# When POOL starts the additions of the first channel group during the bit search of a Conformer, sparse-attention and MoE block

### What is the reference?

```python
hn = rmsnorm(h, norm_mix_g[l])
proj = hn @ w_in[l]
glu_val, glu_gate, q, k, v, qi, ki, wi = jnp.split(proj, cuts, axis=-1)
u = glu_val * jax.nn.sigmoid(glu_gate)
u = causal_depthwise_conv(u, conv_w[l], conv_b[l])
...
s_h = jax.nn.relu(jnp.einsum('bqhd,bsd->bqhs', qib, ki).astype(jnp.float32))
s_idx = jnp.einsum('bqhs,bqh->bqs', s_h, wib.astype(jnp.float32))
s_idx = jnp.where(adm, s_idx, -jnp.inf)
_, sel = lax.top_k(s_idx, k_sel)
...
h = h + jnp.concatenate([u, a], axis=-1) @ w_out[l]
h = h + moe_ffn(rmsnorm(h, norm_ffn_g[l]), ...)
return rmsnorm(h, norm_final_g)
```

### What does the change do?

POOL waits, ahead of the addition of product k, not only for that product but also until the bound of pass k + 9 has been announced, that is, for the start of the pass that follows the one behind which ScalarE made the product. This holds for k = 1 to 22; later additions have no such wait. Nothing else differs.

```diff
             def add_products():
                 for k in range(1, TAPS):
                     pool.wait_ge(s_cpr, k + 1)
+                    if k + FIRST_PRODUCT_TALLY + 1 <= 32:
+                        pool.wait_ge(s_try, k + FIRST_PRODUCT_TALLY + 1)
                     if k >= 2:
                         pool.wait_ge(s_pconv, k - 1)
                     nc.gpsimd.tensor_tensor(conv_acc[0], conv_acc[0], conv_prod[k % 3], ALU.add).then_inc(s_pconv, 1)
                     yield
```

### What does the profiler show before the change?

How to read it: one execution, slowest core, us unless ns; L and a number is a source line. 1 busy time by engine, 2 the same in 40 slices (tenths; PEclk the granted TensorE clock), 3 DMA queues, 4 the chain that set the end, 5 groups by cost and what they waited for, 6 DMA issues and landing times.

```text
span 2498.1 us, 38227 instructions
## 1 busy us (share of the span) xinstructions
PE 2337.9 (94%) x15364; PEld 1934.4 (77%) x15374; DVE 1254.1 (50%) x2824; ACT 519.6 (21%) x1098; POOL 642.2 (26%) x567
## 2 busy tenths in 40 slices
PE   7899599799989889999999999999999999999992
PEld 5434244345435589899999999999999999999992
DVE  5499999977353454543333333333333343333333
ACT  4277631103331111111111111111111111111112
POOL 0003439800000023322323323322232233232310
PEclk9899899889999989999999999999999999999996
DMA  6100100001013199799899898888898788886843
GB/s 177 35 34 1 67 1 0 5 8 61 0 45 114 74 358 367 270 319 325 299 321 323 281 311 315 281 306 306 287 312 289 264 316 283 286 303 241 302 154 144
DMA packets 229962, 511.30 MB, mean 205 GB/s; under 512 B 34736, under 2 KB 39216, under 8 KB 229744
## 3 DMA queue, kind: packets, MB, share of 16 engines
q1 hardware_dynamic: 208032, 449.33, 51.9%
q0 software_dynamic: 21744, 59.40, 6.7%
HBM read 474.74 MB, written 33.95 MB: 204 GB/s over the span
## 4 chain that ended last, share of the span: by engine, by line
PE 74%; DVE 3%; issue 2%; ACT 1%; SPq 0%; DVEq 0%; DMA 0%; ACTq 0%
PE ps L903 40%; PE ps L911 20%; PE ps L1661 3%; PE ps L833 2%; PE ps L1613 2%; PE ps L824 2%; PE ps L1651 1%; PE ps L867 1%; PE ps L1674 1%; PE ps L1645 1%; DVE arena L1247 1%; PE ps L1644 0%; PE ps L813 0%; DVE arena L1991 0%; PE ps L802 0%
## 5 line engine op out<-in xcount | busy, mean ns | idle before, releaser
L903 PE MATMUL ps<-arena 128*128 128x128 f32 (+8 forms) x8192 | 1033.5, 288 | 4.3 <-issue 4.3
L903 PEld LDWEIGHTS ps<-arena 128*128 128x128 f32 x8192 | 1016.6, 191 | 9.5 <-issue 4.4
L911 PE MATMUL ps<-arena 128*128 128x128 f32 (+8 forms) x4096 | 508.9, 286 | 0.0
L911 PEld LDWEIGHTS ps<-arena 128*128 128x128 f32 x4096 | 505.9, 191 | 0.0
L1146 DVE TENSOR_SCALAR arena<-ps,arena 128x128 f32<-128x128 f32 (+8 forms) x256 | 93.8, 366 | 562.5 <-PE ps L903 562.2
L671 POOL DMA_INDIRECT h_scratch<-arena x151 | 163.0, 1079 | 825.9 <-DVE arena L1137 795.1
L739 ACT ACTIVATE arena<-arena 128x128 f32<-128x128 f32 (+8 forms) x256 | 82.5, 322 | 958.8 <-DVE arena L1146 958.8
L653 POOL DMA_INDIRECT arena<-xn_scratch,arena x151 | 144.0, 953 | 485.5 <-DVE arena L988 385.8
L1529 PE MATMUL ps<-arena 128*128 128x512 f32 (+1 forms) x640 | 239.4, 532 | 25.7 <-ACT arena L1415 24.0
L1130 DVE STREAM_TRANSPOSE arena<-arena 128x320 f32<-128x320 f32 (+2 forms) x128 | 62.7, 490 | 337.2 <-ACT arena L748 336.7
L1529 PEld LDWEIGHTS ps<-arena 128*128 128x128 f32 x640 | 110.5, 192 | 140.2 <-issue 112.8
(11 more groups left out here) (291 smaller groups left out, 1824.8 us busy)
## 6 DMA issues: line engine op xcount, KB each, us to landing
arena<-in_w_gate_up SPq DMA_DIRECT2D x126, 2048.0 KB, 14.4
arena<-in_w_down SPq DMA_DIRECT2D x32, 4096.0 KB, 16.0
arena<-in_w_in SPq DMA_DIRECT2D x6, 2048.0 KB, 8.2
arena<-in_x SPq DMA_DIRECT2D x16, 512.0 KB, 6.0
xn_scratch<-arena SPq DMA_DIRECT2D x9, 512.0 KB, 2.7
h_scratch<-arena SPq DMA_DIRECT2D x9, 512.0 KB, 3.6
arena<-in_w_out SPq DMA_DIRECT2D x1, 4096.0 KB, 14.0
arena<-in_w_gate_up SPq DMA_DIRECT2D x4, 1024.0 KB, 10.6
```

Of the source, the lines that this page charges most:

```text
L903: last = nc.tensor.matmul(ps[:, j % 3, a * CAP:a * CAP + w], w_gu[j // 4][:, k, a, c:c + P], xgT[:, k, 0:w], start=(k == 0), stop=(k == KD ...
L911: return nc.tensor.matmul(ps[:, 3 + f % 4, 0:w], w_dn[it.down][:, k, P * f:P * f + P], hT[:, k, 0:w], start=(k == 0), stop=(k == FJ - 1))
```

### What were the times without the change?

| | before |
|---|---|
| median of 3 runs | 2499.15 us (2497.57 to 2500.07) |
| the profiled execution | 2499.96 us, span 2498.1 us |
| mean granted TensorE clock | 0.966 |
| PE busy | 2337.9 us (94%) |
| DVE busy | 1254.1 us (50%) |
| ACT busy | 519.6 us (21%) |
| POOL busy | 642.2 us (26%) |
| POOL additions of products (L1721) | x30, 59.9 us, 1996 ns each |

### Faster or slower?

Run time went down by 1.1%.

| | before | after |
|---|---|---|
| median | 2498.36 us (2496.78 to 2500.07, 4 runs) | 2471.38 us (2469.97 to 2471.7, 4 runs) |
| span of the profiled execution | 2498.1 us | 2469.9 us |
| mean granted TensorE clock | 0.966 | 0.971 |

The ratio of the times is 0.9891, with a 95% interval of 0.9874 to 0.9908: 27.0 us less. All three groups of rows have changed. The numbers of the lines behind the edit are higher by two: L1721 is now L1723, L1886 is L1888, L1861 is L1863.

What follows compares the result with a forecast made beforehand. The bit search's 32-pass loop over VectorE and ScalarE was taken to bound the kernel, with TensorE waiting. 23 us from the restart, about 1.5 for the clock and 1 for copies, taken as 25 us, gave 2474.5 us, range 2469 to 2483.

Steps and rivals of the forecast that it cites:

- three groups of rows: Profile rows cited: TensorE's 24.0 us idle stretch; its granted clock of 0.54; late passes 5.43 us apart, early ones 3.66.
- TensorE waits for the passes: Bit search: TensorE, its gate and value products finished, idles 24.0 us until ScalarE copies the last between passes 28 and 29.
- A pass that starts together with an addition lasts about 3.66 us: Late search passes: counting operations do not suffer from additions, so 3.66 us instead of 5.43, some 3.9 with a gate copy.
- TensorE restarts near 283 to 284 us: After the search: last copy possible at about 281 us, TensorE's products end near 282; restart instead of 306.4 saves 23 us.
- The three terms of the prediction: Gains: 23 us from TensorE's restart, about 1.5 us for the half clock after idling, 1 us for two value-projection copies.
- the wait for the value copies: Value projection: two copies that wait for the search's last passes; 1 us to be gained.
- moved everything as a block: Behind the restart: projections, POOL's rotations and attention follow TensorE and shift whole.
- Slower, if the later additions hold up ScalarE's buffers or the gate multiplications: Search passes would each wait for POOL: 0.5 us in 20 passes gives 2509 us; chance of slower 0.02.

### Why was the prediction right?

**The main cause.** The kernel became 27.0 us faster (2498.36 to 2471.38 us) because the one 8-column VectorE operation that ends each pass of the bit search no longer waits for POOL's addition. It took 1.94 us when the 2.00 us addition began 0.08 us ahead of it and takes 0.17 us now; 15 such collisions lay ahead of the last gate copy for which TensorE waits. That the cost lay in this operation's fetch from SBUF was shown with the additions left where they were: with the table of bits that it reads put in PSUM it took 0.16 us under a running addition, and the kernel took 2471.94 us. That it is held to the addition's end was shown with additions of half the width: 1.09 us of addition held it for 1.03 us. No work was saved; the addition was moved to where it costs nothing: it now runs under the operations that count scores, at 816 ns on average against 815.

The Trainium skill states this in "SBUF — State Buffer", section "Who interferes with whom": an operation of VectorE with two SBUF inputs contends with a GpSimd operation that reads SBUF, and the later one blocks. The trace agrees with that rule: 1.94 us with both inputs in SBUF against 0.16 us with one of them in PSUM.

**"TensorE waits for the passes."** Right. Its wait ahead of the value projection was 24.0 us and is 1.2 us. Two runs put a price on it. With the passes as short as after the change, TensorE restarted 11.1 us late and POOL's rotations kept ahead of VectorE's row, the kernel took 11.9 us more (2483.31 us). With the new wait ahead of the first ten additions only, 7 of the 15 collisions went, TensorE's wait was 12.7 us and the kernel took 2486.93 us.

**"A pass that starts together with an addition lasts about 3.66 us."** Right: 280.53 - 276.87 = 3.66 us. The prediction had read it from early passes of the kernel before, between whose operations at 208.94 and 212.60 us an addition happened to begin during the counting:

```profile
210.00 2.00 POOL L1721 TENSOR_TENSOR arena<-arena 128x1024 f32<-128x1024 f32 x1 [8.23 <-ACT arena L1385]
```

It had allowed some 3.9 us for a pass with a gate copy; three of these took 3.79 us (from 228.22, 242.99 and 269.42 us on), and one 4.33 us (254.11 to 258.44 us), where ScalarE waited 0.75 us for TensorE.

**"TensorE restarts near 283 to 284 us."** Right: 283.30 us. The shorter passes would have allowed the last copy at 280.4 us (predicted 281), but TensorE's own products ended at 282.1 us, and ScalarE waited 1.79 us for them. A gain on one engine is cut off where the next engine's own work begins, and the prediction had counted that end. That the end stayed near 282 us was partly luck. In the kernel before it held a wait of 1.76 us for a gate copy ahead of the last unit, which the short passes removed:

```profile
168.57 98.07 PE L1585 MATMUL ps<-arena 128*128 128x512 f32 x224 [3.67 <-ACT arena L1396]
268.40 14.00 PE L1585 MATMUL ps<-arena 128*128 128x512 f32 x32 [1.76 <-ACT arena L1415]
```

```profile
169.03 113.10 PE L1585 MATMUL ps<-arena 128*128 128x512 f32 x256 [3.67 <-ACT arena L1396]
```

The first fence is before, the second after. In the execution profiled after the change the same 256 matmuls began 0.46 us later and took 113.10 us instead of 98.07 + 14.00 = 112.07, with a granted clock of 0.66 instead of 0.83 at 165 to 175 us, which nearly made up for the wait.

**The sum: 25 us predicted, 27.0 measured.** The three terms of the prediction add up to 23 + 1.5 + 1 = 25.5 us, and it took 25. The restart gave 23.1 us (predicted 23), the wait for the value copies 1.7 us (predicted 1), and the first 176 matmuls took 77.65 us before and 75.80 us after: 1.85 us, where the granted clock of 305 to 310 us had been 0.54 and is 1.00 (predicted 1.5). That is 26.6 us by the end of the projections. Behind it the prediction had moved everything as a block, but attention began 27.5 us earlier and the output projection 28.3 us. Of the first 0.9 us, TensorE's waits for POOL's last rotations gave 0.52 (12.06 and 11.54 us) and the wait at attention's start 0.36 (3.41 and 3.05 us). The other 0.8 us were not taken apart; the profiled pair differs by 28.2 us where the medians differ by 27.0, so they may be the difference of two executions.

**"Slower, if the later additions hold up ScalarE's buffers or the gate multiplications."** It did not happen. A pass has 3.66 us for an addition of 2.00 us and, in a few passes, a multiplication of 1.27 us. Both just fit: in three passes with both, the multiplication was still running when the first of the three 8-column operations at the pass's end began, and that operation took 0.29 to 0.30 us instead of 0.17. The first of the three:

```profile
230.47 1.28 POOL L1730 TENSOR_TENSOR arena<-arena 128x512 f32<-128x512 f32 x1
```

```profile
231.48 0.29 DVE L1882 TENSOR_TENSOR arena<-arena 128x8 int32<-128x8 f32 x1
```

These are the 0.13 us by which the three passes are longer than 3.66 us.

**Why all late additions collided.** ScalarE starts a pass with VectorE, and its product is done just ahead of the pass's last operation, so that the addition begins there. A gate copy puts ScalarE behind, and it catches up over a few passes: in the kernel before, the third addition began 0.61 us after the last operation of its pass (217.35 and 216.74 us), the fourth 0.15 us after it (220.55 and 220.40 us), and the fifth 0.08 us ahead of it (223.98 and 224.06 us). From there on each collision leaves ScalarE idle, 2.13 us in a pass without a gate copy and 1.17 us in one with it, so that a copy no longer leads an addition past the operation. It was not a phase into which the passes had fallen once: with the new wait ahead of the first ten additions, the 11th still passed, behind a gate copy, and the 12th collided again (1.94 us at 250.48 us), as did all behind it.

### What carries over to other kernels?

When a tiny operation shows the duration of another engine's long one, look up what that engine began just ahead of it. Then move the long operation behind the point or feed the tiny one from PSUM; both gave some 27 us here (2471.38 and 2471.94 us), and dropping the second tensor for a constant gave nothing. Count the gain only up to where the waiting engine's own work ends, and ask which engine will now come first in the next stage where both meet.

### What did the runs show of the hardware beside that?

**An operation with one SBUF input and a constant is held too.** As an xor with a constant the 8-column operation took 1.95 us behind the start of an addition, as with two tensors. The Trainium skill, in "VectorE: DVE Perf Modes", section "Mode 2×_2P — use both read ports for one tensor", says that such an operation can read one SBUF tensor through both read ports, also in float32. The 1.95 us agree with it; that this mode was on is inferred, since no row names it. The counting operations, which have one SBUF tensor too but also write a count, were not slowed (816 ns).

**A row of VectorE operations can shut POOL out for as long as it lasts.** Before and after the change POOL was at its rotations 8.1 and 5.0 us before VectorE began its convolution (372.72 and 380.81 us, 346.08 and 351.04 us), and no first operation of a rotation took more than 2.22 us. With the projections started 12.5 us late VectorE was first by 9.9 us (351.54 and 361.47 us), and POOL's first operation took 61.06 us, to the end of VectorE's 57 operations; the kernel took 2531.59 us. With VectorE made to wait for that one operation of POOL it took 0.72 us, and the kernel 2483.31 us. VectorE's 90 operations of this kind took 1742 ns in the median after the change, and 1276 ns where POOL had been shut out. Why POOL, once at work, keeps getting its turn even after short gaps was not tried. The change has narrowed POOL's lead from 8.1 to 5.0 us: a further change that lets VectorE begin earlier and not POOL could lose more here than it gains. No run tried this.
